# Zero-padded moving sums on GpSimd, a new order of small steps in three mixers, first weights in two transfers

## The diff under test

The pool's input `us` and the four buffers of partial sums get zeroed columns ahead of their first value, so that each doubling step is one addition over 256 columns, where the kernel before copies the head of 1, 2, 4 or 8 columns and adds the rest; GpSimd clears the pads once, early in the even mixer. Small steps, casts (`+h`) and subtractions (`+l`) have other places in the strings of all three mixers. At the start the first half chunk of weights comes in two transfers with a semaphore each, TensorE's first half is done by input quarters rather than by blocks of output, the cast of the first chunk (`whi 0`) stands behind the two casts of the turned input, and there are 15 warm-up matmuls in place of 18. The diff, with the MOBA and ODD strings cut:

```diff
-WARM_START, WARM_BETWEEN = 18, 0
+WARM_START, WARM_BETWEEN = 15, 0
...
 MOBA = """
-@q0 head rope0.1.0
-@k0 t0.0 rope0.1.1 t0.1 t1.0 +h t1.1 t2.0 t2.1 rope0.0.0 t3.0 t3.1 t4.0 rope0.0.1 t4.1 t5.0 +h t5.1 t6.0 t6.1 t7.0
...
+@q0 head +h +h
+@k0 t0.0 rope0.1.1 t0.1 t1.0 t1.1 rope0.1.0 rope0.0.0 t2.0 rope0.0.1 t2.1 t3.0 t3.1 t4.0 t4.1 t5.0 t5.1 t6.0 t6.1 t7.0
...
 EVEN = """
-@z0 head xconv0 f1.0 dtsoft f1.1 xsilu0 f2.0 xconv1 +l +h +h f2.1 spread0 f3.0 f3.1 +l +l spread1 +h xsilu1 xconv2
-ends +h btok xconv3 f4.0 xconv4 +l +l f4.1 cb decay0 xsilu2 +h xsilu3 f5.0 f5.1 xsilu4 f6.0 f6.1 decay1 spread2
-xtok0.0 xconv5 f7.0 f7.1 decay2 ysum0 +h +l xtok0.1 state0 +l xsilu5 spread3 +h f8.0 us0 ysum1 sum0 spread4 ysum2
-xtok1.0 yoff2 decay3 f8.1
-@z1 t0.0 t0.1 +l spread5 us1 t1.0 t1.1 decay4 t2.0 sum1 t2.1 ysum3 xtok1.1 state1 mix0 t3.0 t3.1 spread6 +h decay5
-ysum4 t4.0 +h t4.1 t5.0 t5.1 +l t6.0 mix1 yoff3 decay6 ysum5 spread7 t6.1 sum2 +h +l t7.0 zsilu1.0 t7.1
-@z2 t0.0 t0.1 t1.0 t1.1 zsilu1.1 t2.0 t2.1 ysum6 decay7 yoff6 t3.0 t3.1 sum3 t4.0 mix2 t4.1 t5.0 t5.1 +h t6.0 +l t6.1
-t7.0 zsilu2.0 zsilu2.1 t7.1 +h ysum7 mix3
-@even_out yoff7 t0.0 t0.1 t1.0 gate t1.1 t2.0 +h t2.1 rows5 t3.0 yt0 t3.1 yt1 +l +l yt2 yt3 t4.0 t4.1 t5.0 t5.1 t6.0
-t6.1 +l t7.0 +l t7.1 e8 +h +l +h e9 +h e10 e11 end
+@z0 head xconv0 f1.0 f1.1 dtsoft f2.0 xconv1 xsilu0 +l spread0 +h xconv2 +l f2.1 f3.0 f3.1 ends +l spread1 +h xsilu1
++l btok xconv3 +h xconv4 f4.0 f4.1 spread2 +h xsilu2 +l cb xsilu3 decay0 f5.0 decay1 f5.1 xsilu4 f6.0 f6.1 xtok0.0
+xconv5 +l +h xsilu5 f7.0 xtok0.1 decay2 spread3 f7.1 +l ysum0 +h ysum1 us0 spread4 f8.0 decay3 sum0 +h xtok1.0 state0
+f8.1 ysum2
+@z1 yoff2 t0.0 t0.1 us1 +l t1.0 t1.1 spread5 sum1 decay4 t2.0 t2.1 xtok1.1 ysum3 state1 t3.0 +h spread6 mix0 t3.1
+decay5 ysum4 t4.0 t4.1 mix1 t5.0 decay6 +l t5.1 t6.0 zsilu1.0 t6.1 ysum5 spread7 yoff3 +h zsilu1.1 +h t7.0 t7.1 sum2
+@z2 t0.0 +l t0.1 t1.0 t1.1 t2.0 ysum6 sum3 t2.1 decay7 yoff6 t3.0 +h t3.1 t4.0 t4.1 mix2 zsilu2.0 t5.0 t5.1 t6.0 t6.1
++l mix3 t7.0 ysum7 t7.1 yoff7 zsilu2.1
+@even_out rows5 gate t0.0 t0.1 +h t1.0 t1.1 t2.0 t2.1 t3.0 +l yt0 t3.1 yt1 yt2 t4.0 yt3 t4.1 t5.0 t5.1 +l +h t6.0 e8
+t6.1 t7.0 +l +l e9 t7.1 +h +l e10 e11 +h +h end
 """
 ODD = """
...
-           ("turn0", 1, 1), ("full", 1, 0), ("first", 0), ("full", 0, 1), ("full", 1, 1), ("square", 0), ("square", 1), ("whi", 0),
-           ("first", 1), ("turned0", 0, 1), ("turned0", 1, 1), ("rest", 0, 0, 1), ("rest", 0, 1, 1), ("wlo", 0),
+           ("turn0", 1, 1), ("full", 1, 0), ("first", 0), ("full", 0, 1), ("full", 1, 1), ("square", 0), ("square", 1),
+           ("first", 1), ("turned0", 0, 1), ("turned0", 1, 1), ("whi", 0), ("rest", 0, 0, 1), ("rest", 0, 1, 1), ("wlo", 0),
...
-    us = area_at(area.at).take([128, 4, S])
+    us = area_at(area.at).take([128, 4, S + 1])
...
-    sums = [area_at(brow_at + 1024 * i).take([128, S]) for i in range(4)]
+    rows_area = area_at(brow_at)
+    pads = (8, 4, 8, 4)
+    sums = [rows_area.take([128, n + S]) for n in pads[:3]]
     yo = area.take([128, 2, 256])
+    sums.append(area.take([128, pads[3] + S]))
...
+    def summed(i, back=0):
+        return sums[i][:, pads[i] - back:pads[i] - back + S]
...
-        def first_half(blk):
+        def first_half(quarter):
...
-            pe.wait_ge(s_first, 16)
-            for kt in range(4):
-                ins = mm(ps[:, blk, 0:S], W[:, kt, blk * 128:(blk + 1) * 128], XF[:, kt, :], start=kt == 0, stop=False)
+            pe.wait_ge(s_first[quarter], 16)
+            for blk in range(2):
+                for kt in (2 * quarter, 2 * quarter + 1):
+                    ins = mm(ps[:, blk, 0:S], W[:, kt, blk * 128:(blk + 1) * 128], XF[:, kt, :], start=kt == 0, stop=False)
...
         def pool_sums(g):
-            bufs = sums[2 * (g % 2):2 * (g % 2) + 2]
-            src = us[:, g, :]
+            at = 2 * (g % 2)
             pool.wait_ge(s_us, g // 2 + 1)
+            pool.wait_ge(s_pads, 5)
...
-            for i in range(g + 1):
-                sh, dst = 1 << i, bufs[i % 2]
-                if i:
-                    pool.settle()
-                copy(dst[:, 0:sh], src[:, 0:sh])
-                pool.own(tt(dst[:, sh:S], src[:, sh:S], src[:, 0:S - sh], ALU.add))
-                src = dst
+            pool.own(tt(summed(at), us[:, g, 1:S + 1], us[:, g, 0:S], ALU.add))
+            for i in range(1, g + 1):
+                pool.settle()
+                pool.own(tt(summed(at + i % 2), summed(at + (i + 1) % 2), summed(at + (i + 1) % 2, 1 << i), ALU.add))
...
+        def clear_pads():
+            pool.wait_ge(*x_ready(4, 7))
+            memset(us[:, :, 0:1], 0.0).then_inc(s_pads, 1)
+            for i in range(4):
+                memset(sums[i][:, 0:pads[i]], 0.0).then_inc(s_pads, 1)
...
-        for half, done in ((0, s_first), (1, s_raw[0])):
-            cols = slice(half * CW // 2, (half + 1) * CW // 2)
-            dma(wraw[:, 0, cols], wts[0, :, cols]).then_inc(done, 16)
+        for c0, c1, done in ((0, 512, s_first[0]), (512, 1024, s_first[1]), (1024, CW, s_raw[0])):
+            dma(wraw[:, 0, c0:c1], wts[0, :, c0:c1]).then_inc(done, 16)
```

More of the change, by code:

```diff
@@ L153 @@
 MOBA = """
-@q0 head rope0.1.0
-@k0 t0.0 rope0.1.1 t0.1 t1.0 +h t1.1 t2.0 t2.1 rope0.0.0 t3.0 t3.1 t4.0 rope0.0.1 t4.1 t5.0 +h t5.1 t6.0 t6.1 t7.0
-t7.1
[L157 to L166, removed]
+@q0 head +h +h
+@k0 t0.0 rope0.1.1 t0.1 t1.0 t1.1 rope0.1.0 rope0.0.0 t2.0 rope0.0.1 t2.1 t3.0 t3.1 t4.0 t4.1 t5.0 t5.1 t6.0 t6.1 t7.0
@@ new lines @@
+t7.1
+@v0 t0.0 cross0.1.1 t0.1 t1.0 t1.1 cross0.1.0 +l t2.0 t2.1 t3.0 cross0.0.0 t3.1 t4.0 t4.1 t5.0 +l s0 t5.1 t6.0 t6.1
+t7.0 n0 t7.1 +h +l vcopy0 cross0.0.1
+@q1 +l t0.0 t0.1 +h t1.0 t1.1 u0 t2.0 n1 s2 t2.1 n2 u1 n3 t3.0 s4 t3.1 t4.0 t4.1 t5.0 t5.1 u2 n4 t6.0 t6.1 u3 +h t7.0
+n5 +h t7.1 +l u4
+@k1 t0.0 p3 s6 t0.1 +l t1.0 t1.1 t2.0 t2.1 rope1.1.0 n6 t3.0 t3.1 u5 t4.0 t4.1 t5.0 t5.1 n7 t6.0 +h u6 t6.1 rope1.1.1
+t7.0 t7.1 rope1.0.1 +h rope1.0.0
+@v1 cross1.1.0 t0.0 +l t0.1 t1.0 t1.1 u7 t2.0 t2.1 t3.0 t3.1 cross1.0.0 +h t4.0 +l t4.1 cross1.1.1 s8 t5.0 +l t5.1 n8
@@ L167 @@
+t6.0 cross1.0.1 p7 s10 t6.1 t7.0 n9 u8 n10 vcopy1 t7.1 s12 u9 +h
+@moba_out t0.0 +l t0.1 n11 t1.0 n12 u10 t1.1 n13 u11 t2.0 p11 u12 s14 n14 t2.1 u13 +l t3.0 n15 +h p13 u14 t3.1 u15 e4
+p15 e5 e6 e7 +h +l end
 """
 EVEN = """
-@z0 head xconv0 f1.0 dtsoft f1.1 xsilu0 f2.0 xconv1 +l +h +h f2.1 spread0 f3.0 f3.1 +l +l spread1 +h xsilu1 xconv2
-ends +h btok xconv3 f4.0 xconv4 +l +l f4.1 cb decay0 xsilu2 +h xsilu3 f5.0 f5.1 xsilu4 f6.0 f6.1 decay1 spread2
-xtok0.0 xconv5 f7.0 f7.1 decay2 ysum0 +h +l xtok0.1 state0 +l xsilu5 spread3 +h f8.0 us0 ysum1 sum0 spread4 ysum2
@@ L181 @@
 @cq fills head
[L182 to L190, removed]
+@ckv lrms0.0 t0.0 t0.1 lsq0.1 t1.0 t1.1 t2.0 t2.1 t3.0 lrms0.1 +h lsq1.0 t3.1 lsq1.1 t4.0 t4.1 t5.0 t5.1 t6.0 t6.1
+forget +l fsoft t7.0 +l +h lrms1.0 t7.1 f0.0 +h lrms1.1 +l f0.1 fcrows f1.0 latent0 qcopy0 fcum latent1 kcopy0 f1.1
+@vf +h latent2 t0.0 t0.1 t1.0 +l t1.1 t2.0 s16 t2.1 s17 t3.0 t3.1 t4.0 n16 s18 t4.1 krope u16 t5.0 t5.1 n17 s19 +h +l
++l t6.0 t6.1 u17 t7.0 n18 t7.1 n19 vfcopy qcopy1 f2.0 f2.1 +h f3.0 u18 +h f3.1 u19 +l
+@uq +l t0.0 kcopy1 +h t1.0 s20 n20 p19 s21 t2.0 s22 t3.0 u20 n21 t0.1 queries0 t1.1 t2.1 +h n22 t3.1 queries1
+@ukv +h u21 t0.0 s23 t1.0 u22 p21 across0.0 kvs0 +l t0.1 across0.1 t1.1 n23 kvs1 across0.2
+@odd_out t0.0 u23 t0.1 across0.3 +l +h t1.0 across1.0 +l t1.1 across1.1 s24 across1.3 +l t2.0 n24 across1.2 s25 s26
+u24 n25 p23 t2.1 +h u25 n26 s27 s28 t3.0 n27 u26 p25 s29 n28 u27 s30 e4 s31 n29 n30 n31 p27 +l u28 t3.1 u29 g4 u30 p29
+u31 rows7 e5 p31 e6 g5 e7 +h g6 end
 """
@@ L480, in program @@
     Ph = area.take([128, 4, S], F32R)
-    us = area_at(area.at).take([128, 4, S])
+    us = area_at(area.at).take([128, 4, S + 1])
     Pl = area.take([128, 4, S], F32R)
+    area.at += 32
     xtok, xdt = (area.take([128, 2, D]) for _ in range(2))
@@ L522, in program @@
     s_id, s_in, s_row = sem("s_identity_loaded"), sem("s_constants_loaded"), sem("s_rows_loaded")
-    s_vec, s_first, s_full = sem("s_vectors_loaded"), sem("s_first_half_chunk_loaded"), sem("s_first_x_copied")
+    s_vec, s_full = sem("s_vectors_loaded"), sem("s_first_x_copied")
+    s_first = [sem(f"s_first_weights{n}_loaded") for n in range(2)]
     s_zeros = sem("s_zeros_made")
@@ L549, in program @@
     s_ah, s_dready, s_psum = sem("s_a"), sem("s_decay_logs"), sem("s_pool_summed")
+    s_pads = sem("s_pool_pads_cleared")
     s_pdiff, s_mix, s_ph, s_pl = sem("s_pool_diff"), sem("s_pool_mixed"), sem("s_pool_hi"), sem("s_pool_lo")
@@ L1031, in even_step @@
                 pe.wait_ge(s_pdiff, g + 1)
-                mm(ps[:, bank, 0:S], pwt[:, g, :], sums[2 * (g % 2) + (g + 1) % 2][:], start=True,
+                mm(ps[:, bank, 0:S], pwt[:, g, :], summed(2 * (g % 2) + (g + 1) % 2), start=True,
                    stop=True).then_inc(s_mix, 1)
@@ L1290, in even_step @@
                 act.wait_ge(s_f, F_AT["even", 7 + k[0]])
```

(27 more changed lines are left out.)

## What the kernel has to compute

```python
POOL_WINDOWS = (2, 4, 8, 16)

def multiscale_pool(u, pool_w, pool_scale):
    ug = u.reshape(b, s, ng, POOL_GROUP)
    cs = jnp.cumsum(ug, axis=1)
    for g, w in enumerate(POOL_WINDOWS):
        c = cs[:, :, g]
        lagged = jnp.pad(c, ((0, 0), (w, 0), (0, 0)))[:, :s]
        count = jnp.minimum(pos + 1, w)[None, :, None]
        means.append((c - lagged) / count)
    diff = jnp.stack(means, axis=2) - ug
    y = jnp.einsum('bsgc,gcd->bsgd', diff, pool_w)
    return y.reshape(b, s, POOL_WIDTH) * pool_scale

def even_mixer(x, ...):
    u, z, xbc, dt = jnp.split(x @ w_in, [c1, c2, c3], axis=-1)
    return jnp.concatenate([multiscale_pool(u, ...), mamba2_ssd(z, xbc, dt, ...)], axis=-1) @ w_out
```

## The kernel as it stood

| | |
|---|---|
| time, median of 3 runs | 1210.66 us (1210.61 to 1211.92) |
| profiled execution, time | 1211.39 us |
| profiled execution, span | 1210.1 us |
| TensorE matmul busy | 1195.6 us (99%), 6678 matmuls |
| TensorE weight load busy | 1029.6 us (85%) |
| VectorE busy | 891.9 us (74%) |
| ScalarE busy | 649.0 us (54%) |
| GpSimd busy | 59.9 us (5%) |
| the 18 warm-up matmuls | 1.19 to 5.40 us of the span, 4.21 us |
| granted TensorE clock, mean | 0.999 |

### Profiler output for the unedited kernel

One profiled execution on the slowest core, in us unless ns is written; L12 is line 12 of the kernel. 1 busy time (PEld: TensorE's weight loads), 2 busy tenths in 40 slices (PEclk: granted clock), 3 DMA queues, 4 the chain that ended last, 5 costly groups with the idle time before them and its releaser, 6 DMA issues. The chain is left out here.

```text
span 1210.1 us, 16639 instructions
## 1 busy us (share of the span) xinstructions
PE 1195.6 (99%) x6678; PEld 1029.6 (85%) x6678; DVE 891.9 (74%) x1221; ACT 649.0 (54%) x830; POOL 59.9 (5%) x80
## 2 busy tenths in 40 slices
PE   9999999999999999999999999999999999999997
PEld 8888888888887888888898888888888987888886
DVE  6977989837776798874688787776467568777744
ACT  6545666635566666653585645444327674544430
POOL 0000000000000000000006310000012001000000
PEclk9999999999999999999999999999999999999999
DMA  9755455564533465565524557555527432755530
GB/s 355 248 204 191 171 178 198 188 221 167 187 119 134 179 196 182 179 217 200 178 78 141 167 212 246 186 197 191 177 90 261 140 139 96 253 199 183 188 125 35
DMA packets 32510, 217.81 MB, mean 180 GB/s; under 512 B 3745, under 2 KB 4017, under 8 KB 7857
## 3 DMA queue, kind: packets, MB, share of 16 engines
q1 hardware_dynamic: 30560, 210.39, 49.8%
q0 software_dynamic: 1728, 6.29, 1.6%
q10 hardware_dynamic: 144, 0.07, 0.0%
HBM read 215.67 MB, written 1.05 MB: 179 GB/s over the span
## 5 line engine op out<-in xcount | busy, mean ns | idle before, releaser
L942 PE MATMUL ps<-t,t 128*128 128x512 f32 (+3 forms) x2328 | 535.2, 386 | 0.0
L1503 DVE TENSOR_TENSOR t<-t,t 128x2048 fp32r<-128x2048 f32 (+3 forms) x200 | 448.0, 2252 | 95.3 <-PE ps L942 85.6
L942 PEld LDWEIGHTS ps<-t,t 128*128 128x128 f32 x2328 | 422.6, 188 | 80.4 <-issue 0.5
L1184 ACT CAST t<-t 128x2048 fp32r<-128x2048 f32 (+3 forms) x200 | 374.6, 1883 | 204.6 <-PE ps L942 102.8
L873 PE MATMUL ps<-t,t 128*128 128x512 f32 x1274 | 306.0, 390 | 0.3 <-DVE t L1624 0.3
L873 PEld LDWEIGHTS ps<-t,t 128*128 128x128 f32 x1274 | 238.7, 188 | 52.3 <-ACT t L1184 0.9
L879 PEld LDWEIGHTS ps<-t,t 128*128 128x128 f32 x1456 | 187.2, 191 | 7.5
L879 PE MATMUL ps<-t,t 128*128 128x256 f32 x1456 | 189.5, 283 | 0.0
L1577 DVE SCALAR_TENSOR_TENSOR t<-t,t,t 128x254 f32<-128x254 f32 (+1 forms) x176 | 73.2, 478 | 10.2 <-ACT t L1201 10.2
L1241 ACT CAST t<-t 128x512 fp32r<-128x512 f32 x44 | 27.3, 620 | 96.9 <-DVE t L1608 96.9
L1624 DVE TENSOR_REDUCE t<-ps 128x512 f32<-128x1024 f32 x40 | 48.9, 1223 | 41.0 <-PE ps L881 41.0
(11 more groups left out here) (210 smaller groups left out, 866.0 us busy)
## 6 DMA issues: line engine op xcount, KB each, us to landing
t<-in_wts SPq DMA_DIRECT2D x192, 1024.0 KB, 5.0
t<-in_rows POOLq DMA_DIRECT2D x12, 512.0 KB, 4.2
t<-in_wts SPq DMA_DIRECT2D x4, 528.0 KB, 4.1
t<-in_wts SPq DMA_DIRECT2D x2, 768.0 KB, 5.7
t<-in_wts SPq DMA_DIRECT2D x2, 592.0 KB, 4.1
t<-in_x_in SPq DMA_DIRECT2D x2, 512.0 KB, 4.1
t<-in_wts SPq DMA_DIRECT2D x2, 512.0 KB, 7.0
out<-t SPq DMA_DIRECT2D x4, 256.0 KB, 2.0
```

The source lines that it names most:

```text
L942: ins = mm(ps[:, t_bank(stage, t, j), 0:c1 - c0], a, w[:, k, c0:c1], start=kt == 0 and part == 0, stop=kt == KTS[stage] - 1 and part == 2)
L1184: copy(wh[:, k, 0:w], wraw[:, r, 0:w]).then_inc(s_hi, 1)
L1503: tt(wl[:, k, 0:w], wraw[:, r, 0:w], wh[:, h, 0:w].bitcast(F32), ALU.subtract).then_inc(s_lo, 1)
```

## Expected

The prediction took TensorE to bound the kernel, busy for 1195.6 of 1210.1 us. From 1210.7 us it took 2.2 us for the mixers and 0.8 us for the start: 1207.7 us, range 1205.0 to 1210.8.

## On the chip

The edit hardly moved the run time (-0.3%).

The changed kernel takes 1207.05 us (median of 9 runs, 1206.69 to 1208.91), the kernel before 1210.97 us (median of 9, 1210.61 to 1211.92): a ratio of 0.997, 95% interval 0.9961 to 0.9979. The profiled execution of after has a span of 1207.6 us and took 1208.91 us, the longest of the nine, so the trace shows 2.5 us of the 3.9 us between the medians.

What follows compares the result with a forecast made beforehand.

Steps and rivals of the forecast that it cites:

- TensorE's named waits in the mixers: Even, attention and odd mixers: TensorE's waits total some 4.5 us; the new places remove half net, 2.2 us.
- GpSimd's copies of the first columns: Pool sums: copies lie off TensorE's path; of VectorE's 3.4 us waits at most 0.7 us comes through, at the pool's matmul.
- the spreads of the state-space mixer's logs: Even mixer: 1.8 us of TensorE's waits put down to log spreads, beside 0.7 us for pool sums.
- The start: First projection: earlier quarter chunk and input casts ahead of the weights' cast start the full-rate stretch about 0.8 us earlier.
- The strongest way to the other side: Even mixer: a step ahead of its data stalls TensorE some 5 us, not 2.5; time 1213.5 us; slower given 0.08.

## Afterwards

### Why the prediction was right, and where its steps missed

The forecast of 1207.7 us, faster, was met by 1207.05 us. The main cause of the 3.9 us between the kernels is the one named: TensorE, busy for 99% of the span, lost idle time in the mixers. Put in alone, the three new orders gave 2.9 us (1208.03 us against 1210.96 us), and the padded sums alone 1.7 us (1209.26 us). Together they give less than the sum of the two, because in the even mixer both work on the same stall, 1.53 us of TensorE behind VectorE: the orders alone removed it, the sums alone took 0.55 us off it. The even mixer fell by 1.44 us with the sums alone, 0.62 us with the orders alone, 1.27 us with both.

- *The prediction added up TensorE's named waits in the mixers, 4.5 us, and took half of it, 2.2 us, as won.* The mechanism was right and the size too small. By the stages' lengths the mixers gained 1.04 us (attention), 1.27 us (even) and some 0.9 us (odd, in the executions in which no late weights stood in it): 3.2 us, not 2.2 us. The attention mixer lost all its idle time, 1.38 us; no new stall came in its place, though the same matmuls were busy 0.34 us longer.
- *GpSimd's copies of the first columns were put off TensorE's path, with at most 0.7 us of its sums coming through.* This step failed. With the zero-padded sums and nothing else the even mixer fell from 121.64 to 120.20 us, and putting its old order back into the changed kernel left the time at 1207.06 us. The 0.7 us was only the direct wait, of the pool's own matmul, and the padded sums removed it. Another 0.55 us went by two steps: VectorE sat 1.10 us on GpSimd's sums, and the next instruction in its queue was the one that frees a PSUM bank for TensorE, which stood idle for 1.53 us and, with the padded sums, for 0.98 us. The waits list names VectorE for that; GpSimd is one row further back. The prediction took this wait for one on the spreads of the state-space mixer's logs; its releaser, L1763, is the addition that empties the bank.
- *The start was to begin the full-rate stretch 0.8 us earlier, by earlier weights and the input's casts ahead of the weights' cast.* Over-sized. Three profiled executions with the new start and 15 warm-ups began the full-rate stretch at 14.44, 14.81 and 14.95 us, three with the old start at 15.05, 14.87 and 15.11 us: 0.3 us in the mean (14.73 against 15.01). The edits of the start alone gave 1210.5 us against 1210.96 us, and the interval of that ratio (0.9987 to 1.0005) holds no change at all. The earlier landing of the first quarter of weights, on which the 0.8 us rested, did not come reliably: behind the 1 MB of x in the same queue, the quarter was waited for until 7.90 us in one execution and 8.41 us in another, the half until 8.35 us in the kernel before and 8.16 us in another execution with its start. From the first real matmul to the full rate the new start took 0.13 to 0.17 us less. And the turns of the input took from 1.9 to 3.0 us from one execution to the next, a spread of 1.1 us that is larger than the whole expected gain.
- *The strongest way to the other side: a step of the new order stands ahead of its data in the even mixer, and TensorE stalls for some 5 us there in place of 2.5 us.* It came in small: 0.7 us and 0.4 us of new waits there, and with the sums padded the new even order won nothing. The removed 2.5 us outweigh it. The 1213.5 us given for it is not its own sum, which is 1210.7 + 2.5 = 1213.2 us.

The errors went opposite ways, 1.0 us too little in the mixers and 0.5 us too much at the start, and so by luck the sum was nearer than its terms. The stages give 3.2 + 0.3 = 3.5 us of the 3.9 us between the medians; the rest is not placed.

### What to carry to other kernels

A wait that the profile puts down to one engine may belong to another: look at the instruction ahead of the releaser in its queue, and at what that one waited for. Here 1.10 us of waiting for GpSimd stood behind a stall of 1.53 us put down to VectorE, and taking ten tiny copies off an engine that is busy for 5% of the span gave 1.7 us. How much of such a wait comes back shows only in a run: with the padded sums alone it was 0.55 us of the 1.53 us. When a change has several parts, time each alone and measure the length of the stage in the trace: two parts that work on the same stall don't add up, and one of them may be left out, as the even mixer's new order could be here.

### What the runs showed of the hardware

*GpSimd's small operations have no fixed cost.* Two rows of the kernel before, from the timelines of GpSimd and VectorE:

```profile
669.02 2.13 POOL L1969 COPY t<-t 128x2 f32<-128x2 f32 x1
```

```profile
668.40 2.70 DVE L1503 TENSOR_TENSOR t<-t,t 128x2048 fp32r<-128x2048 f32 x1
```

A copy of two columns took 2.13 us and ended at 671.15 us, when VectorE's subtraction ended at 671.10 us; a copy of four columns elsewhere took 0.19 us. In the changed kernel, additions of 256 columns took 0.61 us or, three in a row beside such a subtraction, 5.25 us together. The Trainium skill, page "SBUF — State Buffer", section "Who interferes with whom", says that a VectorE instruction with two inputs in SBUF contends with a GpSimd instruction that reads SBUF; this trace agrees, with 2.13 us for two columns. An instruction removed from such a chain can no longer be held up there, but those that stay still are: the fourth group's sums took 7.45 us before (667.02 to 674.47 us) and 6.65 us in the changed kernel (660.81 to 667.46 us).

*TensorE's early speed differs between executions of the same start.* The weight loads of the turns took 229 ns in the median in the profiled execution of the changed kernel and 156 ns in one with the same instructions ahead of them, going down to 139 ns in both; the change came near 7 us of the span in the first and near 6 us in the second. The view by stretches prints a granted clock of 1.00 there, but the trace's first record of that clock, at the full level (2.4 GHz), stands at 7.09 us in the first and at 6.06 us in the second, and none stands ahead of it. Ahead of the record a turn started every 0.21 us and behind it every 0.11 us, about a factor of two, as between the lower of TensorE's two levels (1.2 GHz) and the full one. TensorE had run warm-up matmuls from 1.18 or 1.19 us on in every execution. Where the record stands at 4.42 to 5.49 us (four executions) the turns took 1.91 to 2.25 us, at 6.06 us 2.62 us, at 7.09 and 7.38 us 3.04 and 2.98 us. The Trainium skill, page "TensorE: Matmul & The Clock Gate", Part 1, says that the array starts at the lower level and that the point of its rise varies from run to run; the executions here agree, with 4.42 to 7.38 us. This makes differences of some tenths at the start unfit to be read from one trace.
